# Expert weights in 2 MB loads with 16 KB runs, the token gather as rows plus transposes, and the scatter moved behind the next expert's up products

## The edit

w1 comes in four loads of 2 MB and w2 in two. In a load of w1 partition p gets rows 2p and 2p+1 of 256, in one of w2 rows 4p to 4p+3 of 512, so each partition's part is one run of 16 KB in HBM. A pair of slots is given back as a whole. The gather gives token rows (four products 512 wide), ScalarE copies them to SBUF, four transposes with a stride turn them, and VectorE scales them into `xT_e`. The scatter of expert e-1 stands behind the up products of expert e. The bias row is loaded behind an expert's first w1 load.

```diff
-        NPRE, PER = len(PRE), 12
+        NPRE, PER = len(PRE), 6
...
+            def up_rows(e, j):
+                return w1[bass.ds(e, 1), 256 * j:256 * j + 256, :].rearrange("a (p i) n -> p (a i n)", i=2)
+            def down_rows(e, j):
+                return w2[bass.ds(e, 1), 512 * (j - 4):512 * (j - 4) + 512, :].rearrange("a (p i) n -> p (a i n)", i=4)
+            def load_pair(e, j):
+                sp.dma_start(pair_slots(j), up_rows(e, j) if j < 4 else down_rows(e, j)).then_inc(s_slot_loaded[2 * j], 16)
...
             with sp.Fori(1, N_EXP) as e:
                 for j in range(PER):
-                    sp.wait_ge(s_ring_used, e * PER + (NPRE + j - SLOTS + 1))
-                    if j < 8:
-                        load_up(e, j)
-                    else:
-                        load_down(e, j)
-                    if j == 8:
+                    sp.wait_ge(s_ring_used, e * PER + (NPRE + j - PER + 1))
+                    load_pair(e, j)
+                    if j == 0:
                         load_bias(e)
...
-            def gather():
-                for k in range(KT):
-                    for h in range(TH):
-                        t = mm(banks(0, 1, CAP)[:, k, :], HN[:, h, 128 * k:128 * k + 128], pick[:, h, :],
-                               start=k + h == 0, stop=k + h == KT)
+            def gather_rows():
+                for h in range(TH):
+                    for c in range(2):
+                        t = mm(PS[CAP * c:CAP * c + CAP, 0, :], pick[:, h, :], HN[:, h, 512 * c:512 * c + 512],
+                               start=h == 0, stop=h == 1)
+                return t
+            def turn_x():
+                for b in range(4):
+                    lo = 256 * (b // 2) + b % 2
+                    t = transpose(PS[:, 3, 128 * b:128 * b + 128], x_e[:, lo:lo + 255:2], ident)
                 return t
...
             def expert_products(e, first=False):
+                pe.wait_ge(s_xT_ready, e + 1)
                 pe.wait_ge(s_gu_free, e + 1)
                 pe.wait_ge(s_b1_loaded, (e + 1) * 16)
                 up_bias()
-                pe.wait_ge(s_xT_ready, e + 1)
-                for k in range(KT):
-                    pe.wait_ge(s_slot_loaded[moe_slot(k)], (e + (pre_loads(moe_slot(k)) + 1)) * 16)
-                    up(k).then_inc(s_ring_used, 1)
-                pe.wait_ge(s_gp_ready, e + 1)
-                turn_gpick().then_inc(s_gpt_done, 1)
-                pe.wait_ge(s_pe_ready, e + 2)
-                gather().then_inc(s_gathered, 1)
+                for j in range(4):
+                    pe.wait_ge(s_slot_loaded[2 * j], (e + (pair_loads(j) + 1)) * 16)
+                    up(j).then_inc(s_ring_used, 1)
...
+                else:
+                    pe.wait_ge(s_y_evac, e)
+                    scatter().then_inc(s_scattered, 1)
+                pe.wait_ge(s_gp_ready, e + 1)
+                turn_gpick().then_inc(s_gpt_done, 1)
+                pe.wait_ge(s_pe_ready, e + 2)
+                gather_rows().then_inc(s_gathered, 1)
                 pe.wait_ge(s_act_ready, e + 1)
                 pe.wait_ge(s_gpt_evac, e + 1)
                 turn_act().then_inc(s_actT_done, 1)
+                pe.wait_ge(s_rows_got, e + 2)
+                turn_x().then_inc(s_x_turned, 1)
                 pe.wait_ge(s_actT_evac, e + 1)
-                pe.wait_ge(s_xT_ready, e + 2)
-                for n in range(4):
-                    pe.wait_ge(s_slot_loaded[moe_slot(8 + n)], (e + (pre_loads(moe_slot(8 + n)) + 1)) * 16)
+                for n in range(2):
+                    pe.wait_ge(s_slot_loaded[8 + 2 * n], (e + (pair_loads(4 + n) + 1)) * 16)
                     down(n).then_inc(s_ring_used, 1)
-                pe.wait_ge(s_y_evac, e + 1)
-                scatter().then_inc(s_scattered, 1)
...
+            def copy_rows():
+                return fn(x_e, PS[:, 0, :], ACT.Copy)
```

More of the change, by code:

```diff
@@ L40 @@
           ("g_pre_2", 8), ("mu_shift_2", 17), ("w0_2", 4), ("a0_2", 4), ("k_k_2", 4), ("k_a_2", 4),
-          ("r_k_2", 4), ("ln_x_w_2", 4), ("ln_x_b_2", 4)]
+          ("r_k_2", 4), ("ln_x_w_2", 4), ("ln_x_b_2", 4), ("g_ffn_x", 8)]
 P_AT, _at = {}, 0
@@ L190, in two_blocks @@
         probT = tk(buf(6), S)
-        xT_e = tk(buf(3, 0, 512), CAP)
+        xT_e = buf(3, 0, 512).rearrange("p (b h c) -> p b h c", b=4, h=2)
         actT = buf(3, 512, 1024).rearrange("p (b h c) -> p b h c", b=4, h=2)
@@ L199, in two_blocks @@
         gpick = tk(buf(5, 640, 896), 128)
+        x_e = buf(5, 1024, 1536)
         b2_all, gT = buf(6, 0, 1024), buf(6, 1024, 1280)
@@ L405, in two_blocks @@
         s_ov_base = sem("s_ov_base")
-        s_slot_loaded = [sem(f"s_slot_loaded{i}") for i in range(SLOTS)]
+        s_rows_got = sem("s_rows_got")
+        s_x_turned = sem("s_x_turned")
+        s_slot_loaded = {i: sem(f"s_slot_loaded{i}") for i in (0, 1, 2, 3, 4, 5, 6, 8, 10)}
         def rows_of(w, k, n=1):
@@ L430, in two_blocks, with pair_slots @@
         USED_PA, USED_UP, USED_PB, USED_OUT, USED_PG = 43, 44, 46, 54, 62
-        NPRE, PER = len(PRE), 12
+        NPRE, PER = len(PRE), 6
         MOE_END = NPRE + PER * N_EXP
-        assert PER == SLOTS and NPRE % PRE_SLOTS == 0
+        assert 2 * PER == SLOTS and NPRE % PRE_SLOTS == 0
         POST_SLOTS = (4, 5)
-        def moe_slot(j):
-            return j
+        def pair_slots(j):
+            return ring[:, 2 * SLOT * j:2 * SLOT * (j + 1)]
         def pre_loads(sl):
@@ L443, in loads_before, with pair_loads @@
         def loads_before(sl):
-            return pre_loads(sl) + N_EXP
+            return pre_loads(sl) + (N_EXP if sl % 2 == 0 else 0)
+        def pair_loads(j):
+            return pre_loads(2 * j)
         POST_ORDER = [n for n in range(len(POST)) if n not in (29, 30, 31)]
@@ L507, in _ @@
             sp.wait_ge(s_ring_used, C_OUT)
[L508 to L512, removed]
+            load_pair(0, 2)
+            for j in range(2):
+                sp.wait_ge(s_w_rest, NPRE - PRE_SLOTS + 2 * j + 2)
+                load_pair(0, j)
             sp.wait_ge(s_ring_used, NPRE)
[L514 to L517, removed]
+            for j in range(3, PER):
+                load_pair(0, j)
             with sp.Fori(1, N_EXP) as e:
                 for j in range(PER):
-                    sp.wait_ge(s_ring_used, e * PER + (NPRE + j - SLOTS + 1))
-                    if j < 8:
-                        load_up(e, j)
-                    else:
-                        load_down(e, j)
-                    if j == 8:
+                    sp.wait_ge(s_ring_used, e * PER + (NPRE + j - PER + 1))
+                    load_pair(e, j)
+                    if j == 0:
                         load_bias(e)
@@ L535, in _ @@
                     sp.wait_ge(s_ov_sc, e * (N_BLK - 1) + 1)
[L536 to L542, removed]
+                    for j in range(PER):
+                        sp.dma_start(pair_slots(j), up_rows(e, j) if j < 4 else down_rows(e, j)).then_inc(s_ov_loaded, 16)
                     sp.dma_start(b1_rows[0:33:32, :], b1[bass.ds(e, 1), :].rearrange("a (b n) -> (a b) n", b=2))\
@@ L549, in _ @@
                 if n < 2:
-                    sp.wait_ge(s_ring_used, MOE_END - PER + sl + 1)
+                    sp.wait_ge(s_ring_used, MOE_END - PER + sl // 2 + 1)
                 elif n in (30, 31):
@@ L815, in up_bias, with up @@
                            b1_rows[32 * b:32 * b + 1, 512 * c:512 * c + 512], start=True, stop=False)
[L817 to L822, removed]
+            def up(j):
+                w = tk(pair_slots(j), 2 * D)
+                for i in range(2):
+                    for b in range(2):
+                        for c in range(2):
+                            t = mm(PS[CAP * c:CAP * c + CAP, 2 + b, :], xT_e[:, 2 * (j % 2) + i, j // 2, :],
+                                   w[:, i, D * b + 512 * c:D * b + 512 * c + 512], start=False, stop=j == 3 and i == 1)
                 return t
@@ L830, in turn_act @@
             def turn_act():
-                for b in range(4):
-                    t = transpose(PS[:, 1, 128 * b:128 * b + 128], act_e[:, 128 * b:128 * b + 128], ident)
+                for i in range(4):
+                    t = transpose(PS[:, 1, 128 * i:128 * i + 128], act_e[:, i:512:4], ident)
                 return t
             def down(n):
-                w = tk(slot(moe_slot(8 + n)), D)
-                for i in range(2):
-                    k = 2 * n + i
+                w = tk(pair_slots(4 + n), D)
+                for i in range(4):
                     for c in range(2):
-                        t = mm(PS[CAP * c:CAP * c + CAP, 0, :], actT[:, k % 4, k // 4, :],
-                               w[:, i, 512 * c:512 * c + 512], start=k == 0, stop=k == KT - 1)
+                        t = mm(PS[CAP * c:CAP * c + CAP, 0, :], actT[:, i, n, :],
+                               w[:, i, 512 * c:512 * c + 512], start=n + i == 0, stop=n + i == 4)
                 return t
@@ L853, in _ @@
```

(40 more changed lines are left out.)

## The computation

```python
def moe_ffn(h, w_router, b_router, w1, b1, w2, b2):
    ...
    logits = (hf @ w_router + b_router).astype(jnp.float32)
    top_val, top_idx = lax.top_k(logits, TOP_K)          # 4 of 32
    gates = jax.nn.softmax(top_val, axis=-1)
    ...
    def expert_block(args):
        e, tok, g = args
        xb = hf[tok]
        gu = xb @ w1[e] + b1[e]
        gate = jnp.minimum(gu[:, :D_FF], SWIGLU_LIMIT)
        up = jnp.clip(gu[:, D_FF:], -SWIGLU_LIMIT, SWIGLU_LIMIT)
        act = (up + 1.0) * gate * jax.nn.sigmoid(SWIGLU_ALPHA * gate)
        return (act @ w2[e] + b2[e]) * g[:, None]
    ...
    out = jnp.zeros((n_tok, d), h.dtype).at[row_tok].add(y.reshape(n_rows, d))
```

## Baseline

| What | Value |
|---|---|
| median of three runs | 1621.5 us |
| the profiled execution's own time | 1623.97 us |
| its span | 1622.2 us |
| TensorE busy | 1486.5 us (92%) |
| DMA busy share in most slices of the experts | 0.9 or more, 412 to 420 GB/s |
| chain: up products (L821) / bias load / gather (L806) / down (L841) | 28% / 13% / 7% / 6% of the span |
| gather, L806, busy over 33 gathers | 125.0 us |
| scatter, L849, busy over 32 experts | 63.6 us |
| loads of w1 / w2, from issue to landing, median | 9.5 / 9.3 us |

### One profiled run, no edit

One profiled execution on the slowest core, in us unless ns is written; L12 is line 12 of the kernel. 1 busy time (PEld: TensorE's weight loads), 2 busy tenths in 40 slices (PEclk: granted clock), 3 DMA queues, 4 the chain that ended last, 5 costly groups with the idle time before them and its releaser, 6 DMA issues.

```text
span 1622.2 us, 22461 instructions
## 1 busy us (share of the span) xinstructions
PE 1486.5 (92%) x9295; PEld 871.4 (54%) x9295; DVE 457.9 (28%) x669; ACT 346.8 (21%) x483; POOL 60.8 (4%) x63
## 2 busy tenths in 40 slices
PE   6998888999999999999999999999997999999996
PEld 6897775343343343343343343343343887887675
DVE  4474442121121121121121111111112556633365
ACT  5553531011011011011011011011012454300033
POOL 1220000000000000000000000000000112020000
PEclk9999986899999999999999999999999889999998
DMA  8536636899999999999999999999993443212332
GB/s 313 177 130 135 228 106 239 336 420 415 419 419 415 415 415 415 415 415 412 415 416 413 415 414 414 414 418 412 414 417 137 149 143 131 91 67 65 119 113 95
DMA packets 93152, 483.11 MB, mean 298 GB/s; under 512 B 8176, under 2 KB 9712, under 8 KB 59184
## 3 DMA queue, kind: packets, MB, share of 16 engines
q1 hardware_dynamic: 90368, 474.77, 73.9%
q0 software_dynamic: 1840, 6.05, 1.8%
q10 hardware_dynamic: 896, 1.57, 0.3%
HBM read 479.22 MB, written 3.15 MB: 297 GB/s over the span
## 4 chain that ended last, share of the span: by engine, by line
PE 73%; DMA 16%; ACT 4%; DVE 4%; issue 1%; SPq 1%; ACTq 0%; DVEq 0%
PE PS L821 28%; DMA cst<-in_b_expert_in_dram 13%; PE PS L806 7%; PE PS L841 6%; PE PS L1032 6%; PE PS L621 3%; PE PS L1064 3%; PE PS L622 3%; PE PS L623 3%; PE PS L627 2%; PE PS L814 2%; PE PS L629 2%; PE PS L628 2%; DMA ring<-in_w_mem_q_dram 2%; DMA big<-in_mem_dram 1%
## 5 line engine op out<-in xcount | busy, mean ns | idle before, releaser
L821 PE MATMUL PS<-ring,big 128*64 128x512 f32 x2048 | 448.7, 596 | 0.0
L821 PEld LDWEIGHTS PS<-ring,big 128*64 128x64 f32 x2048 | 144.7, 137 | 302.6 <-issue 302.6
L841 PE MATMUL PS<-ring,big 128*64 128x512 f32 x1024 | 228.9, 600 | 22.0 <-ACT big L1425 22.0
L1880 DVE TENSOR_SCALAR big<-PS 128x512 f32<-128x512 f32 x32 | 22.1, 692 | 796.9 <-PE PS L821 796.9
L841 PEld LDWEIGHTS PS<-ring,big 128*64 128x64 f32 x1024 | 71.2, 138 | 159.4 <-issue 129.6
L1419 ACT ACTIVATE big<-big 128x512 f32<-128x512 f32 x32 | 20.2, 630 | 556.3 <-DVE big L1880 556.3
L806 PE MATMUL PS<-big 128*128 128x64 f32 x1056 | 125.0, 278 | 0.6 <-DVE big L1867 0.6
L806 PEld LDWEIGHTS PS<-big 128*128 128x128 f32 x1056 | 123.8, 196 | 1.1 <-DVE big L1867 1.1
L1714 DVE TENSOR_TENSOR w_rest<-ring,w_high 128x1024 fp32r<-128x1024 f32 x49 | 66.7, 1367 | 66.5 <-ACT w_high L1269 66.5
L1693 DVE TENSOR_TENSOR w_rest<-ring,w_high 128x2048 fp32r<-128x2048 f32 x28 | 65.3, 2336 | 67.8 <-ACT w_high L1260 67.7
L849 PE MATMUL PS<-big 64*128 64x512 f32 x256 | 63.6, 615 | 22.3 <-ACT big L1428 22.3
(11 more groups left out here) (379 smaller groups left out, 1774.6 us busy)
## 6 DMA issues: line engine op xcount, KB each, us to landing
ring<-in_w_expert_in_dram SPq DMA_DIRECT2D x256, 1024.0 KB, 9.5
ring<-in_w_expert_out_dram SPq DMA_DIRECT2D x128, 1024.0 KB, 9.3
ring<-in_w_in_dram SPq DMA_DIRECT2D x32, 1024.0 KB, 5.1
ring<-in_w_mem_kv_dram SPq DMA_DIRECT2D x8, 1024.0 KB, 5.2
ring<-in_w_out_dram SPq DMA_DIRECT2D x8, 1024.0 KB, 5.0
ring<-in_w_mem_q_dram SPq DMA_DIRECT2D x4, 1024.0 KB, 26.2
ring<-in_w_mem_o_dram SPq DMA_DIRECT2D x4, 1024.0 KB, 7.8
ring<-in_w_ple_gate_dram SPq DMA_DIRECT2D x4, 1024.0 KB, 4.9
```

Source lines behind the costliest of these rows:

```text
L821: t = mm(PS[CAP * c:CAP * c + CAP, 2 + b, :], xT_e[:, k, :], w[:, D * b + 512 * c:D * b + 512 * c + 512], start=False, stop=k == KT - 1)
L841: t = mm(PS[CAP * c:CAP * c + CAP, 0, :], actT[:, k % 4, k // 4, :], w[:, i, 512 * c:512 * c + 512], start=k == 0, stop=k == KT - 1)
```

## Measured

The kernel now needs 2.5% less time.

The changed kernel takes 1581.7 us as the median of eight runs (1578.9 to 1583.3), against 1622.1 us (1620.6 to 1624.3) for the kernel before, measured eight times: a ratio of 0.9748, with a 95% interval of 0.9737 to 0.9758, or 40.5 us less. The profiled execution after the change has a span of 1578.2 us.

What follows compares the result with a forecast made beforehand. The prediction took the weight stream, at 414 GB/s, as the bound. Its terms, 28 us from the rate, about 4 from the start and about 9 from the end, made about 40 us: 1582 us, range 1566 to 1608.

Steps and rivals of the forecast that it cites:

- That the weight stream bounds, and that longer runs speed it up: Weight loads: DMA engines always busy at 414 GB/s; fewer packets give 427, 29.5 us per expert, 28 us less in all.
- TensorE's path of 27.5 to 28 us: TensorE's work per expert, 29.7 us before: gather 3.8 to about 2 us, some 0.5 us of transposes added, 1.3 us wait gone.
- The 1.3 us that the prediction gave to the copy ahead of the scatter: TensorE's path per expert: the wait of 1.3 us for the copy ahead of the scatter goes.
- alone buys little, since the stream bounds: TensorE's path per expert: shortening it to 27.5 to 28 us buys little by itself, because the weight stream bounds.
- The start, about 4 us: Between 300 and 310 us, DMA engines half idle with the ring full: a shorter TensorE path gives about 4 us back.
- That the wait for the bias row only shows the queue's backlog: Steady stretch of the experts: the chain runs through the bias row, which was taken only to show the queue's backlog.
- this term: End of the weight stream: with the bias early TensorE follows the loads, some 9 us stay, about 9 us are gained.
- The rival: Weight stream: 16 KB runs no faster or slower, 2 MB grains make TensorE wait; 400 GB/s, 1635 us; chance of slower 0.05.
- unchanged rate: Weight stream: if its rate merely stays as before, the kernel takes near 1607 us.

## Looking back

### Why the prediction was right in its time, and which of its terms were off

**The main cause.** The 40.5 us come from three parts. Longer runs made the weight stream faster, a shorter TensorE path could follow it, and the early bias row (8 KB, which the products of an expert wait for) let TensorE follow closely. The rows between the first and the last have one or two of them missing. "Per expert" is the mean over the 30 rounds from the landing of the second expert's last weights to that of the last expert's. All is in us; the times are medians (the kernel before took 1623.0 us beside the four variants), the rest is from the profiled executions.

| Kernel | weights land, per expert | last weights landed | down products ended | time |
|---|---|---|---|---|
| before | 30.38 | 1228.6 | 1248.2 | 1622.1 |
| before, bias row early | 30.42 | 1225.8 | 1229.8 | 1606.5 |
| after, with TensorE's old path | 30.01 | 1217.4 | 1236.2 | 1611.4 |
| after, with the old short runs | 30.38 | 1222.0 | 1228.2 | 1604.5 |
| after, with the bias row late | 34.99 | 1357.6 | 1382.5 | 1759.5 |
| after | 29.65 | 1199.3 | 1205.8 | 1581.7 |

Once the bias row is early, the long-run loads alone gave nothing (1611.4 against 1606.5 us; some 8 us of it are the price of strided reads in that variant, an estimate from 0.27 us in each of 31 rounds). The short path with the old runs gave 2 us (1604.5), and both together gave 25 us (1581.7). No run has the short path with 1 MB loads, or with the bias row late and the loads of before. With TensorE's old path TensorE set the pace at 29.96 us per expert; with the short path it needs 27.5 us, and the stream sets the pace, at 30.4 us with short runs and at 29.67 us with runs of 16 KB.

**That the weight stream bounds, and that longer runs speed it up: right.** The DMA engines stayed saturated and moved 424 GB/s by the length of a round, against 414 before. The forecast had 427 GB/s and 0.9 us less for each expert, 28 us in all; measured were 0.7 us for each, 22 us in all. Putting the old runs back cost 22.8 us. The size was a little high, the mechanism right: with the loads still 2 MB and only the runs short, the round was 30.42 us, so it is the runs, and with them the number of packets, and not the number of loads.

The Trainium skill, in "DMA: Bandwidth & Descriptors", section "Why small descriptors are slow (HBM only)", says that every packet carries a fixed overhead of about three cycles inside the DMA engine, and that packing descriptors together to spread it is only worth it at descriptors of 256 B or less. The rounds here agree with a fixed cost (9.4 ns per packet in both steps), but it was still worth having far above 256 B: going from packets of 8 and 4 KB to 16 KB was worth 23 us.

**TensorE's path of 27.5 to 28 us: right, though its terms were not all.** It measured 27.5 us. The gather went from 3.52 to 1.87 us, where 3.8 to 2 was forecast; the transposes of the tokens cost 0.74 us instead of 0.5, and those of the activations, which now read with a stride, 0.68 instead of 0.46. The 1.3 us that the prediction gave to the copy ahead of the scatter were two waits of 0.67 us, one for that copy and one for the copy ahead of the down products; both left the chain. The forecast that the shorter path "alone buys little, since the stream bounds" held: the short path with the old runs was worth 2 us. But the longer runs alone bought nothing either (1611.4 us with the bias row early and TensorE's old path), because TensorE at 29.7 us was only 0.7 us ahead of the old stream and not at all ahead of the new one.

**The start, about 4 us: right in kind, too small.** The half-idle stretch at 300 us (192 GB/s) became 424 GB/s. TensorE began the up products of the second expert at 301.6 instead of 312.7 us, also because its clock, granted 0.79 before in that stretch, was 1.00. The second expert's weights had all landed at 309.9 us instead of 317.1: 7 us. It took the shorter path to get them, as the prediction said: in the changed kernel with TensorE's old path they landed at 317.0 us, and with the short path and the old runs at 310.6. But the early bias row has a share: moved alone in the kernel before, it brought them to 313.1 us.

**That the wait for the bias row only shows the queue's backlog: right for the pace; the lag it causes was priced too low.** Moving that row alone left the weights landing every 30.42 us (30.38 before), so the row was no bound on the stream. But it kept TensorE far behind the stream. Before, the last bias row landed at 1221.1 us, 2.9 us behind the last w1 load (1218.2), and only then could TensorE begin that expert, with 15 us of bias and up products that could mostly have been done by then. With the row early, one eighth of the up products (1.94 us) was left when the last w1 load landed. Moving the row alone cut the stretch from the last landing to the end of the down products from 19.6 to 4.0 us, and the kernel took 16.5 us less. In the changed kernel that stretch is 6.5 us (1199.3 to 1205.8), 13.1 us less than before.

The prediction had 9 us for this term, and the slip is in its subtraction. It let 9 us stay after the last landing, copy and scatter included, which is what the trace shows (the scatter ended at 1208.5 us, 9.2 us after it). But it took them from the 19 us to the end of the down products before, and not from the 22.3 us to the end of the scatter before (1250.9).

The landing of the last w2 load before the change, issued at 1218.0 us, and after it, issued at 1176.3 us (each row: issues, KB of one, median us from issue to landing):

```profile
ring<-in_w_expert_out_dram SPq DMA_DIRECT2D x1, 1024.0 KB, 10.6
```

```profile
ring<-in_w_expert_out_dram SPq DMA_DIRECT2D x1, 2048.0 KB, 23.0
```

**The sum.** 28, 4 and 9 us were forecast. In the traces the last weights land 29.3 us earlier (22 us from the rate, 7 us from the start), the end is 13.1 us shorter, and 1.6 us come from behind the stage: 44.0 us between the two profiled spans, 40.5 us between the medians. The rate was taken 6 us too high, start and end together 7 us too low, and the two errors cancelled. That the forecast of 1582 us fell within 1 us of the measured time is partly luck.

**The rival did not come.** Runs of 16 KB streamed faster, not slower, and TensorE's clock stayed at 1.00 (2.4 GHz) although it now waits twice in each round for w1: the two waits are 0.5 and 1.2 us long. Where it waited 4.5 us at once, in the changed kernel with the bias row issued late, the granted clock did fall: it was 0.50 (1.2 GHz) between 724 and 729 us, in the bias and up products behind the wait. The 1635 us that the prediction gave this rival at 400 GB/s do not come out of its own numbers: 2 us more in each of 31 rounds put 62 us on 1582, which is 1644 us. Its 1607 us for an unchanged rate were near: with the old runs the changed kernel took 1604.5 us.

### What to carry to other kernels

In a saturated stream look at what small load stands at the end of the queue and gates the next round. Here it did not slow the stream, but it kept TensorE 20 us behind it, and moving one 8 KB row ahead was worth 16 us at the end of the stage. With larger loads in front of it the same wait became a bound: its late place would have cost 178 us. A chain that runs through such a wait does not say which of the two it is; how often the big loads land, before and after, does.

When two engines run within 3% of each other (29.7 and 30.4 us here), making only one of them faster shows next to nothing (2 us at most here, and 25 us for both); price the pair, and test the parts together as well as alone. Runs of 16 KB beat runs of 8 and 4 KB even when every load is 2 MB, if the products can be fed in that row order, which here cost a stride in the transposes.

### What the runs showed of the hardware that was not expected

A weight packet cost 9.4 ns beyond its bytes, the same from 2048 to 1280 and from 1280 to 768 packets for each expert. The packets' own durations have to be read with care. Medians of 162 ns for 4 KB and 309 for 8 KB (kernel before) and 613 for 16 KB had foretold 1586 us for the run with short runs in w1, and it took 1591.4. In that run itself the medians were 314 ns for 8 KB and 615 for 16 KB, so two of 8 KB take 13 ns more than one of 16 KB; and by the means over all these runs (164, 314 and 615 ns) four of 4 KB take some 40 ns more, near 13 ns for each of the three packets saved. That is an even cost per packet, as the rounds have it, but larger than 9.4 ns. The sum of the packets' times is 1.02 of the DMA engines' time with short runs and 1.01 with long ones, so the records overlap a little, and the length of a round is the safer measure.

One thing stays open. Near the end of the stream after the change most of the traffic stops before the last weights have landed, at 1199.3 us:

```profile
1188.00:1190.00 2.00, 0.76 (x4) 0.20 (x4) 0.00 (x0) 0.00 (x0) 0.00 (x0) 1.00 1.00 423
1190.00:1192.00 2.00, 2.00 (x12) 0.71 (x10) 0.00 (x0) 0.00 (x0) 0.00 (x0) 1.00 0.92 277
1192.00:1194.00 2.00, 2.00 (x10) 0.64 (x8) 0.78 (x2) 0.05 (x1) 0.00 (x0) 1.00 0.20 78
1194.00:1196.00 2.00, 2.00 (x12) 0.72 (x10) 1.93 (x4) 0.96 (x2) 0.00 (x0) 1.00 0.12 48
1196.00:1198.00 2.00, 2.00 (x12) 0.72 (x8) 0.48 (x2) 0.60 (x1) 0.00 (x0) 1.00 0.72 144
1198.00:1200.00 2.00, 1.98 (x11) 1.04 (x12) 0.69 (x1) 0.60 (x1) 0.00 (x0) 1.00 0.95 389
```

The traffic that comes back from 1196 us on is nearly all of the next stage's loads, in packets of 512 B and 8 KB. Of the weight packets (16 KB) some 26 began in each microsecond until 1190 us, then 6, and from 1191 to 1199 us only 1 to 4. So most of the DMA engines were through with the weights by 1191 us. At 0.615 us for a packet, what was left is the work of two engines and then of one, up to 8 us behind the others. That fits the two readings of the rate: 428 GB/s on average by the packets, and 424 by the rounds of TensorE, which must wait for the last engine of each load. One percent of the 889 us between the landings is 8 us (an estimate). It is not a matter of the run length: the variant with the old runs and the kernel before with the row early have such a tail too (of 8 us, from 1213 and 1218 us on), while in the kernel before (415 and 414 GB/s) and with TensorE's old path nearly all weight packets had begun within some 2 us of the end. Which engines lagged, and why, the trace does not tell, and no run was made for it.
